# Scores of sparse attention from keys whose high and low halves are stacked on the partitions: two products a map in the place of three

## The chip, the cores and the metric

One Trainium2 chip, all 8 of its NeuronCores. Each core runs the same program on its own 64 of the 512 query positions. The metric is the device time in microseconds (us) of the slowest core, as a median over runs of the whole kernel. Below, PE is TensorE, PEld its weight loads, ACT is ScalarE, DVE is VectorE, POOL is GpSimd, and SP is SyncE, which issues the weight DMAs.

## What is computed

One layer of a decoder trunk at batch 1, 512 positions, width 1024. After an RMSNorm and one wide input projection there are three mixers, each gated and projected, merged, and added to the input. The change touches mixer B, native sparse attention, with 2 groups of 4 heads, head size 64. Cut to what matters:

```
kb, k_win, k_cmp = rms_norm(keys of each branch)            # one key head per group
sc = einsum('bghqd,bgnd->bghqn', qb, k_cmp) * scale         # 32 compressed keys
ss = einsum('bghqd,bgqnld->bghqnl', qb, kb) * scale         # selected blocks: with 8 blocks and top-k 16, all of them
sw = einsum('bghqd,bgkd->bghqk', qb, kw) * scale            # window of 512
out = g0 * softmax(sc) @ v_cmp + g1 * softmax(ss) @ v_slc + g2 * softmax(sw) @ v_win
```

The four heads of a group share that group's keys. Mixer A (differential attention) has four maps of its own kind and isn't changed.

## The kernel before

Everything sits in one function, `hybrid_trunk`. A text, `SCHEDULE` (L25), lists steps such as `sc 4` or `own bg.1`; each engine walks the whole list in that order and does its share of each step, with semaphores between the engines. So each engine's queue is in the order of the list, and an instruction that waits holds all behind it.

**Weights.** `STREAM` (L19) is 45 items of 1 MB; SP issues them into a ring of 7 slots (L455), each when its slot has been used. `own X` steps are the projections of the core's 64 queries out of this ring; `kv` and `cmp` steps are projections for all 512 positions.

**Precision.** Score products need more than one pass of the fast fp32r format. So a value is split into a high half (an ACT copy to fp32r) and a low half (value minus high half, `low`, L737, on DVE). `three` (L1074) then issues three matmuls: high x high, high x low, low x high.

**Layout of B before.** The 128 partitions hold group 0's 64 channels above group 1's. `Q_hi` and `Q_lo` hold, for each of 4 head indices, a block-diagonal matrix: head u of group 0 for 64 columns, head u of group 1 for the other 64, zeros elsewhere (the zeros by POOL, L474). Keys lie in `KB_hi` and `KB_lo` (branch, position). A map is one head index of both groups: 128 rows (2 heads x 64 queries) by 512 keys, from `three` and a bf16 mask product (L1189, L1190). There are 8 such maps, `sc 4` to `sc 11` (S: selected, W: window), and the compressed scores `csc` (L1191) do the same on 32 keys for 4 head indices.

**The steps around it.** In the list, from the first own product of B on:

- `qtr bq`: PE transposes the queries into the bank `tr_bank`; `qtd bq`: ACT copies them to `Q_hi` (L631, L632), then DVE makes `Q_lo` (L844, L845, seen as L738).
- behind that on DVE: the low half of `cmp 0` (L749), `kn sw 1` (L813, L817: normalises keys), the sum of `ks sw 3` (its square roots on POOL, L481, L482), `kn sw 2`, `kn sw 3`.
- `ktr sw 0`, for which PE waits on `kn sw 1`, transposes keys into the same `tr_bank`; `ktd sw 0`: ACT copies them to `KB_hi` (L624), DVE makes `KB_lo` (L839) and frees the bank.
- `ktr sw 1` on PE waits for that free bank; before it PE has `own aq.1` and `own bg.0`.
- behind `ktd sw 0` on DVE: `rdiag` (L798), three low halves of `cmp`, then `ktd sw 1`. `sc 4` on PE waits for `ktd sw 1` (L1185); before it PE has `ktr sw 1` and `cmp 0`.
- for each map: DVE takes the row maxima (`mx`, L890), ACT the exponentials with their sums (L669), DVE scales (`ps`, L900), PE transposes (`pt`), ACT copies (`ptd`, L682). All 8 maps of B use one PSUM bank, so `sc n+1` waits for the exponentials of `sc n` (L1184).
- `cmpd` (L920): DVE scales the compressed projections, behind `cmp 3` on PE and ahead of `mx 5` on DVE.
- `pv` (L1218, L1223): the maps times the values, into `oB`.

## Time and profile before

| | |
|---|---|
| median of 3 runs | 206.71 us (206.03 to 208.11) |
| the profiled execution's own time | 205.29 us |
| its span on the slowest core (core 4) | 203.7 us |
| spans of the eight cores | 201.6 to 203.7 us |
| mean granted TensorE clock | 0.990 (core 4) to 1.000 (core 7) |
| PE busy | 192.4 us (94% of the span) |
| DVE, ACT, POOL busy | 80.3, 68.7, 33.2 us |
| moved by DMA | 53.51 MB, mean 263 GB/s |

The ends of matmuls are modelled; the distance between the starts of two matmuls in a row is what one costs. "Idle before" is the time that an engine sat still ahead of an instruction, and "<-" names what ended it.

### The profile page before, as it was taken

How to read it: one execution, taken by the hardware profiler on the slowest of the kernel's cores; microseconds unless marked ns; L12 is line 12 of the kernel's file. 1: busy time of each engine (PE TensorE's matmuls, PEld its weight loads, DVE VectorE, ACT ScalarE, POOL GpSimd, SP SyncE). 2: the span in 40 equal slices, each digit the busy share in tenths (PEclk: the TensorE clock that was granted, in tenths of full speed). 3: DMA queues.
4: the chain of work that ended last, by engine and by line, in shares of the span. 5: the costliest groups of instructions: out<-in, count | busy, mean ns of one | idle time of the engine just before them, and what ended most of it. 6: DMA issues, size and time to landing. Idle time of an engine off the chain costs nothing.

```text
span 203.7 us, 3542 instructions; the slowest of 8 cores (201.6 to 203.7 us)
## 1 busy us (share of the span) xinstructions
PE 192.4 (94%) x1138; PEld 127.9 (63%) x1138; DVE 80.3 (39%) x167; ACT 68.7 (34%) x145; POOL 33.2 (16%) x53
## 2 busy tenths in 40 slices
PE   7999779899999999999999999999999999987893
PEld 7788558665678656564766755454746486872661
DVE  0557656267655756252222020464365101004301
ACT  3457801484134452430322354423523012211000
POOL 6100662562200040000000016143000000001000
PEclk9999996999999999999999999999999999999999
DMA  6999999999999509903999997999999994305942
GB/s 139 265 319 331 351 330 344 323 341 348 338 346 338 214 0 264 333 24 132 245 306 343 333 370 282 283 338 312 354 346 310 299 343 134 156 3 187 267 167 52
DMA packets 8258, 53.51 MB, mean 263 GB/s; under 512 B 944, under 2 KB 1200, under 8 KB 2224
## 3 DMA queue, kind: packets, MB, share of 16 engines
q1 hardware_dynamic: 7504, 50.39, 75.0%
q10 hardware_dynamic: 736, 2.88, 4.7%
q8 instruction: 10, 0.16, 0.3%
q14 instruction: 8, 0.07, 0.1%
HBM read 53.01 MB, written 0.26 MB: 262 GB/s over the span
## 4 chain that ended last, share of the span: by engine, by line
PE 80%; DMA 11%; SPq 2%; issue 2%; ACT 2%; DVE 1%; POOL 0%; DVEq 0%; ACTq 0%; POOLq 0%
DMA ring<-wst 11%; PE PS L1067 11%; PE PS L1075 8%; PE PS L1011 8%; PE PS L1077 8%; PE PS L1076 8%; PE PS L1235 7%; PE PS L1083 4%; PE PS L1016 4%; PE PS L1020 3%; PE PS L1205 2%; PE PS L1050 2%; PE PS L1218 2%; PE PS L1035 2%; PE PS L1030 2%
## 5 line engine op out<-in xcount | busy, mean ns | idle before, releaser
L1067 PE MATMUL PS<-ring,ho 128*64 128x512 f32 x96 | 22.9, 602 | 0.0
L1011 PE MATMUL PS<-ring,ho 128*64 128x256 f32 x160 | 19.0, 384 | 3.2 <-DMA ring<-wst 2.6
L481 POOL TENSOR_SCALAR st<-st 128x4 f32<-128x4 f32 (+3 forms) x12 | 3.2, 267 | 110.5 <-DVE st L806 63.1
L1075 PE MATMUL PS<-kv_hi,hT_hi 128*128 128x512 f32 x48 | 20.7, 431 | 0.0
L1076 PE MATMUL PS<-kv_lo,hT_hi 128*128 128x512 f32 x48 | 19.4, 405 | 0.0
L1077 PE MATMUL PS<-kv_hi,hT_lo 128*128 128x512 f32 x48 | 19.4, 404 | 0.0
L669 ACT ACTIVATE Pr<-PS,st 128x512 f32<-128x512 f32 x12 | 8.2, 687 | 29.3 <-DVE st L890 19.9
L1011 PEld LDWEIGHTS PS<-ring,ho 128*64 128x64 f32 x160 | 11.4, 137 | 10.0 <-issue 5.9
L1235 PE MATMUL PS<-WT,xn_sb 128*128 128x256 f32 x64 | 14.3, 382 | 0.0
L482 POOL TENSOR_TENSOR st<-st,half_pow 128x4 f32<-128x4 f32 (+3 forms) x12 | 14.0, 1168 | 1.8
L1235 PEld LDWEIGHTS PS<-WT,xn_sb 128*128 128x128 f32 x64 | 12.0, 190 | 3.2 <-issue 1.6
L890 DVE TENSOR_REDUCE st<-PS 128x1 f32<-128x512 f32 x12 | 8.3, 689 | 12.7 <-PE PS L1190 12.3
L738 DVE TENSOR_TENSOR kv_lo<-ring,kv_hi 128x512 fp32r<-128x512 f32 x12 | 8.1, 689 | 11.2 <-ACT kv_hi L562 11.1
L1067 PEld LDWEIGHTS PS<-ring,ho 128*64 128x64 f32 x96 | 6.1, 136 | 9.4 <-issue 8.9
L1077 PEld LDWEIGHTS PS<-kv_hi,hT_lo 128*128 128x128 f32 x48 | 9.3, 194 | 2.4
L1076 PEld LDWEIGHTS PS<-kv_lo,hT_hi 128*128 128x128 f32 x48 | 9.5, 197 | 2.0
L1075 PEld LDWEIGHTS PS<-kv_hi,hT_hi 128*128 128x128 f32 x48 | 9.5, 198 | 1.9
L744 DVE SCALAR_TENSOR_TENSOR hT_lo<-head,hT_hi 128x512 fp32r<-128x512 f32 x8 | 6.0, 750 | 10.8 <-ACT hT_hi L552 10.8
L603 ACT ACTIVATE PHT<-PS,head 128x256 f32<-128x256 f32 x8 | 3.8, 473 | 18.5 <-PE PS L1235 18.5
L806 DVE TENSOR_REDUCE st<-sqk 128x4 f32<-128x256 f32 (+1 forms) x10 | 5.2, 522 | 8.8 <-ACT sqk L595 8.7
L552 ACT ACTIVATE hT_hi<-head 128x512 fp32r<-128x512 f32 x8 | 5.7, 718 | 7.6 <-DMA head<-xs_b 3.1
L562 ACT ACTIVATE kv_hi<-ring 128x512 fp32r<-128x512 f32 x12 | 7.3, 624 | 2.5 <-PE PS L1077 2.4
(232 smaller groups left out, 323.6 us busy)
## 6 DMA issues: line engine op xcount, KB each, us to landing
ring<-wst SPq DMA_DIRECT2D x43, 1024.0 KB, 11.5
head<-xs_b SPq DMA_DIRECT2D x2, 1024.0 KB, 12.5
xn_sb<-xn ACTq DMA_DIRECT2D x2, 1024.0 KB, 15.1
head<-xs_a SPq DMA_DIRECT2D x3, 512.0 KB, 7.4
misc_sb<-misc SPq DMA_DIRECT2D x1, 928.0 KB, 16.1
late_sb<-late ACTq DMA_DIRECT2D x1, 384.0 KB, 9.4
head<-xh SPq DMA_DIRECT2D x1, 280.0 KB, 3.4
head<-swh SPq DMA_DIRECT2D x1, 256.0 KB, 3.9
```

Of the source, the lines that this page charges most:

```text
L482: return pool.tensor_tensor(dst, dst, half_pow[0:dst.shape[0], :].broadcast_to(list(dst.shape)), ALU.pow)
L669: act.activation(Pr[:, n % 2, :], map_bank(a), ACT.Exp, bias=negmax[:, n % 2:n % 2 + 1], accum_out=rowsum[:, n % 2:n % 2 + 1]).then_inc(ex ...
L738: return dve.tensor_tensor(dst, src, hi.bitcast(F32), ALU.subtract)
L890: dve.tensor_reduce(negmax[:, n % 2:n % 2 + 1], map_bank(a), AX.X, ALU.max, negate=True).then_inc(maxed, 1)
L1011: ins = pe.matmul(bank[rows_(m), 0:HB], ho[:, k, HALO:QH], w[:, o:o + HB], start=k == 0, stop=k == NK - 1)
L1016: ins = pe.matmul(bank[rows_(m), 0:HID], X[:, l, m, :], w[:, o:o + HID], start=l == 0, stop=l == LP - 1)
L1067: ins = pe.matmul(bank[rows_(n), :], ho[:, k, HALO:QH], w[:, o:o + BW], start=k == 0, stop=k == NK - 1)
L1075: pe.matmul(o, s[0], m[0], start=start, stop=False)
L1076: pe.matmul(o, s[0], m[1], start=False, stop=False)
L1077: return pe.matmul(o, s[1], m[0], start=False, stop=stop)
L1083: ins = pe.transpose(tr_bank[0:v.shape[1], i * n:(i + 1) * n], v, ident[0:n, 0:n])
L1235: ins = pe.matmul(wx_bank(a), xn[:, t, a * P:(a + 1) * P], WT[:, t, :, :].rearrange("p h q -> p (h q)"), start=t == 0, stop=t == NT - 1)
```

## The change

Keys of B go into one tile `KB`, where for each group the 128 partitions hold 64 channels of high halves and the same 64 channels of low halves. The queries are held twice, once on each half of the partitions, so that a product of depth 128 gives high x high + high x low at once, and one with `Q_lo` gives low x high + low x low. A map is now two heads of one group. The order of the steps in `SCHEDULE` isn't touched. The core of the diff, by engine.

Tiles and helpers:

```diff
-        KB_hi, KB_lo = sb("KB_hi", [P, 2, SEQ], F32R, early), sb("KB_lo", [P, 2, SEQ], F32R, early)
+        KB = sb("KB", [P, 2, G, SEQ], F32R, early)
...
-        KC_hi, KC_lo = sb("KC_hi", [P, CP], F32R), sb("KC_lo", [P, CP], F32R)
+        KC = sb("KC", [P, G, CP], F32R)
...
+        def rows_of(n):
+            return slice(n * DK, (n + 1) * DK)
+        def keys_of(n, g, t):
+            return KB[rows_of(n), :, g, 2 * t * P:2 * (t + 1) * P].rearrange("p b (t s) -> p t b s", t=2)
+        def queries_of(q, n, g):
+            return q[rows_of(n), AH + 2 * g:AH + 2 * g + 2, :]
```

POOL, the zeros, now for the four units of mixer A only:

```diff
-                link(pool.memset(q[0:Q, :, Q:2 * Q].bitcast(F32), 0.0))
-                link(pool.memset(q[Q:2 * Q, :, 0:Q].bitcast(F32), 0.0))
+                link(pool.memset(q[0:Q, 0:AH, Q:2 * Q].bitcast(F32), 0.0))
+                link(pool.memset(q[Q:2 * Q, 0:AH, 0:Q].bitcast(F32), 0.0))
```

ACT: `ktd sw`, `qtd` (the branch of `aq` stays two copies of 64x256), and `kctr`:

```diff
-                        act.activation(KB_hi[:, :, 2 * t * P:2 * (t + 1) * P].rearrange("p b (t s) -> p t b s", t=2),
-                                       tr_bank.rearrange("p (t b s) -> p t b s", t=2, b=2), ACT.Copy).then_inc(tr_hi, 1)
+                        for g in range(G):
+                            ins = act.activation(keys_of(g, g, t), tr_bank[rows_of(g), :].rearrange("p (t b s) -> p t b s", t=2, b=2), ACT.Copy)
+                        ins.then_inc(tr_hi, 1)
...
+                            for n in range(2):
+                                ins = act.activation(queries_of(Q_hi, n, g), tr_bank[rows_of(g), 0:HB].rearrange("p (j s) -> p j s", j=2), ACT.Copy)
+                        ins.then_inc(tr_hi, 1)
...
-                        ins = act.activation(KC_hi[g * DK:(g + 1) * DK, :], tr_bank[0:DK, g * CP:(g + 1) * CP], ACT.Copy)
+                    ins = act.activation(KC[rows_of(0), :, :], tr_bank[0:DK, 0:G * CP].rearrange("p (g b) -> p g b", g=G), ACT.Copy)
```

DVE: `ktd sw`, `qtd bq`, `kctr` and the drain of `pv`:

```diff
-                        lo, hi = (k[:, :, 2 * t * P:2 * (t + 1) * P].rearrange("p b (t s) -> p t b s", t=2) for k in (KB_lo, KB_hi))
-                        free_tr(low(lo, tr_bank.rearrange("p (t b s) -> p t b s", t=2, b=2), hi))
+                        for g in range(G):
+                            ins = low(keys_of(1 - g, g, t), tr_bank[rows_of(g), :].rearrange("p (t b s) -> p t b s", t=2, b=2), keys_of(g, g, t))
+                        free_tr(ins)
...
+                                ins = low(queries_of(Q_lo, n, g), tr_bank[rows_of(g), 0:HB].rearrange("p (j s) -> p j s", j=2), queries_of(Q_hi, g, g))
+                    free_tr(ins)
...
-                        r_ = slice(g * DK, (g + 1) * DK)
-                        ins = low(KC_lo[r_, :], tr_bank[0:DK, g * CP:(g + 1) * CP], KC_hi[r_, :])
+                    ins = low(KC[rows_of(1), :, :], tr_bank[0:DK, 0:G * CP].rearrange("p (g b) -> p g b", g=G), KC[rows_of(0), :, :])
...
-                        src = own_bank(a)[:, 0:HB].rearrange("p (a q) -> p a q", a=HPG)
+                        src, o = halves(own_bank(a)), four(oB[:, :, :])
                         if a == "pv0":
-                            link(dve.tensor_copy(oB[:, :, :], src))
+                            link(dve.tensor_copy(o, src))
                         else:
-                            link(dve.tensor_tensor(oB[:, :, :], oB[:, :, :], src, ALU.add))
+                            link(dve.tensor_tensor(o, o, src, ALU.add))
```

PE: the two products, the maps, the compressed scores, and `pv`, whose moving operand is now one run of 256 elements, before four runs of 64:

```diff
+            def both(o, u, k, stop):
+                pe.matmul(o, Q_hi[:, u, :], k, start=True, stop=False)
+                return pe.matmul(o, Q_lo[:, u, :], k, start=False, stop=stop)
...
-                    k = [v[:, uk, :] for v in ((KA_hi, KA_lo) if u == "A" else (KB_hi, KB_lo))]
-                    three(map_bank(a), (Q_hi[:, uq, :], Q_lo[:, uq, :]), k, True, False)
+                    if u == "A":
+                        three(map_bank(a), (Q_hi[:, uq, :], Q_lo[:, uq, :]), (KA_hi[:, uk, :], KA_lo[:, uk, :]), True, False)
+                    else:
+                        both(map_bank(a), uq, KB[:, uk, (uq - AH) // 2, :], False)
...
-                        three(o, (Q_hi[:, AH + u, :], Q_lo[:, AH + u, :]), (KC_hi[:, :], KC_lo[:, :]), True, False)
+                        both(o, AH + u, KC[:, u // 2, :], False)
...
-                                ins = pe.matmul(bank[rows_(g), 0:HB].rearrange("p (a q) -> p a q", a=HPG), vB[:, t, a, rows_(g)],
-                                                PT[:, t, :, rows_(g)], start=t == 0, stop=t == NT - 1)
+                                ins = pe.matmul(bank[rows_(g), 0:HB], vB[:, t, a, rows_(g)],
+                                                PT[:, t, 2 * g:2 * g + 2, :].rearrange("p j q -> p (j q)"), start=t == 0, stop=t == NT - 1)
```

Host: the gates' weights in the new order of heads:

```diff
+    bbg = widths["bbg"].reshape(D, G, 2, 2, 3).transpose(0, 2, 1, 3, 4).reshape(D, -1)
```

The tiles take as much room as before, and no DMA is changed.

## Rows read from the trace of the kernel before

**Rows 1.** The page, chain that ended last: shares of the span by engine.

```profile
PE 80%; DMA 11%; SPq 2%; issue 2%; ACT 2%; DVE 1%; POOL 0%; DVEq 0%; ACTq 0%; POOLq 0%
```

**Rows 2.** Waits of PE, 28.2 to 178 us: us in total, times, longest.

```profile
PE PS L1011 <- DMA ring<-wst: 1.1, 1, 1.1
PE PS L1011 <- DVEq L825: 0.5, 1, 0.5
PE PS L1243 <- ACT U L659: 0.5, 1, 0.5
```

**Rows 3.** Waits of the SP queue, 28 to 125 us, the longest.

```profile
SPq L449 <- DVE kv_lo L738: 38.3, 3, 16.4
```

**Rows 4.** Timeline of PE, map sc 7: start us, us, engine, line, what.

```profile
80.58 0.40 PE L1075 MATMUL PS<-KB_hi,Q_hi 128*128 128x512 f32 x1
...
81.28 0.39 PE L1190 MATMUL PS<-mask,identb 128*128 128x512 bf16 x1
```

**Rows 5.** Timeline of PE, compressed scores of one head index.

```profile
132.61 0.26 PE L1076 MATMUL PS<-KC_lo,Q_hi 128*128 128x32 f32 x1
...
132.83 0.19 PE L1197 MATMUL PS<-cmask,identb 128*128 128x32 bf16 x1
```

**Rows 6.** Timeline of all engines, 43 to 46.5 us: queries' halves, then keys.

```profile
43.32 0.38 ACT L632 ACTIVATE Q_hi<-PS 64x256 fp32r<-64x256 f32 x1
...
43.80 0.86 DVE L738 TENSOR_TENSOR Q_lo<-PS,Q_hi 64x256 fp32r<-64x256 f32 x2 [0.91 <-ACT Q_hi L632]
...
44.69 0.69 DVE L738 TENSOR_TENSOR kv_lo<-ring,kv_hi 128x512 fp32r<-128x512 f32 x1
...
45.82 0.43 DVE L817 TENSOR_TENSOR kn<-kn,kgain 128x256 f32<-128x256 f32 x1
...
46.47 0.42 PEld L1083 LDWEIGHTS PS<-ident,kn 128*128 128x128 f32 x4 [0.49 <-issue]
```

**Rows 7.** Timeline of all engines, 47 to 54 us: halves of the keys.

```profile
47.23 0.60 ACT L624 ACTIVATE KB_hi<-PS 128x512 fp32r<-128x512 f32 x1 [1.52 <-PE PS L1083]
...
49.39 0.69 DVE L738 TENSOR_TENSOR KB_lo<-PS,KB_hi 128x512 fp32r<-128x512 f32 x1
49.99 0.68 DVE L798 TENSOR_TENSOR Pr<-ident,st 128x512 f32<-128x512 f32 x1
...
50.66 0.42 PEld L1083 LDWEIGHTS PS<-ident,kn 128*128 128x128 f32 x4 [0.39 <-issue]
...
52.40 0.68 DVE L738 TENSOR_TENSOR KB_lo<-PS,KB_hi 128x512 fp32r<-128x512 f32 x1
...
53.92 0.40 PE L1075 MATMUL PS<-KB_hi,Q_hi 128*128 128x512 f32 x1
```

**Rows 8.** Groups of ACT by form: busy us, mean ns of one.

```profile
L687 ACT ACTIVATE T<-PS 32x128 f32<-32x128 f32 x4 | 1.1, 267 | 0.0
```

**Rows 9.** Groups of DVE by form, two that are near the new ones.

```profile
L920 DVE TENSOR_TENSOR T<-PS,rall 64x512 f32<-64x512 f32 x4 | 2.8, 688 | 0.4 <-DVE T L920 0.3
...
L942 DVE TENSOR_TENSOR T<-PS,st 128x128 f32<-128x128 f32 x1 | 0.3, 292 | 0.1
```

**Rows 10.** Timeline of all engines, 55 to 58 us: A's queries.

```profile
55.79 0.43 DVE L827 TENSOR_TENSOR zqa<-zqa,again 128x256 f32<-128x256 f32 x1 [0.20 <-DVE zqa L823]
...
57.68 0.44 PE L1083 MATMUL PS<-ident,zqa 128*128 128x128 f32 x2
```

**Rows 11.** Timeline of all engines at 72 us: the start of map sc 6.

```profile
71.92 0.19 ACT L669 ACTIVATION_READ_ACCUMULATOR Pr<-PS,st 128x1 f32 x1
...
72.17 0.40 PE L1077 MATMUL PS<-kv_hi,hT_lo 128*128 128x512 f32 x1
...
72.55 0.19 PEld L1075 LDWEIGHTS PS<-KB_hi,Q_hi 128*128 128x128 f32 x1 [0.42 <-issue]
```

**Rows 12.** Windows: engines' busy us (instructions), PEclk the granted clock, DMA share, GB/s.

```profile
32.70:35.60 2.90, 2.90 (x8) 2.32 (x9) 1.95 (x13) 0.74 (x3) 0.41 (x2) 0.50 1.04 356
...
188.00:201.00 13.00, 11.69 (x100) 7.69 (x100) 2.97 (x7) 0.77 (x2) 0.00 (x0) 1.00 0.57 182
```

More of the change, by code:

```diff
@@ L122, in hybrid_trunk @@
     hi_jobs = [s for s in tr_jobs if s[0] in ("ktr", "qtr", "kctr")]
-    units = [("A", h, h, h) for h in range(AH)] + [("S", a, AH + a, 0) for a in range(HPG)] + \
-            [("W", a, AH + a, 1) for a in range(HPG)]
+    units = [("A", h, h, h) for h in range(AH)] + [("S", u, AH + u, 0) for u in range(HPG)] + \
+            [("W", u, AH + u, 1) for u in range(HPG)]
     S0, W0 = AH, AH + HPG
@@ L628, in _ @@
                     wait_tr_made(act, job)
-                    u0 = 0 if a == "aq" else AH
-                    src = halves(tr_bank)
-                    act.activation(four(Q_hi[0:Q, u0:u0 + 4, 0:Q]), src[0:Q], ACT.Copy)
-                    act.activation(four(Q_hi[Q:2 * Q, u0:u0 + 4, Q:2 * Q]), src[Q:2 * Q], ACT.Copy).then_inc(tr_hi, 1)
+                    if a == "aq":
+                        src = halves(tr_bank)
+                        act.activation(four(Q_hi[0:Q, 0:AH, 0:Q]), src[0:Q], ACT.Copy)
+                        act.activation(four(Q_hi[Q:2 * Q, 0:AH, Q:2 * Q]), src[Q:2 * Q], ACT.Copy).then_inc(tr_hi, 1)
+                    else:
[3 more added lines that the diff above has]
+                        ins.then_inc(tr_hi, 1)
                 elif kind == "drain":
@@ L721, in _ @@
                     wait_tr_made(act, step)
-                    for g in range(G):
-                        ins = act.activation(KC_hi[g * DK:(g + 1) * DK, :], tr_bank[0:DK, g * CP:(g + 1) * CP], ACT.Copy)
+                    ins = act.activation(KC[rows_of(0), :, :], tr_bank[0:DK, 0:G * CP].rearrange("p (g b) -> p g b", g=G), ACT.Copy)
                     ins.then_inc(tr_hi, 1)
@@ L837, in _ @@
                         wait_hi(dve, job)
-                        lo, hi = (k[:, :, 2 * t * P:2 * (t + 1) * P].rearrange("p b (t s) -> p t b s", t=2) for k in (KB_lo, KB_hi))
-                        free_tr(low(lo, tr_bank.rearrange("p (t b s) -> p t b s", t=2, b=2), hi))
+                        for g in range(G):
+                            ins = low(keys_of(1 - g, g, t), tr_bank[rows_of(g), :].rearrange("p (t b s) -> p t b s", t=2, b=2), keys_of(g, g, t))
+                        free_tr(ins)
                 elif kind == "qtd":
                     wait_hi(dve, ("qtr", a))
-                    u0 = 0 if a == "aq" else AH
-                    src = halves(tr_bank)
-                    low(four(Q_lo[0:Q, u0:u0 + 4, 0:Q]), src[0:Q], four(Q_hi[0:Q, u0:u0 + 4, 0:Q]))
-                    free_tr(low(four(Q_lo[Q:2 * Q, u0:u0 + 4, Q:2 * Q]), src[Q:2 * Q], four(Q_hi[Q:2 * Q, u0:u0 + 4, Q:2 * Q])))
+                    if a == "aq":
+                        src = halves(tr_bank)
+                        low(four(Q_lo[0:Q, 0:AH, 0:Q]), src[0:Q], four(Q_hi[0:Q, 0:AH, 0:Q]))
+                        ins = low(four(Q_lo[Q:2 * Q, 0:AH, Q:2 * Q]), src[Q:2 * Q], four(Q_hi[Q:2 * Q, 0:AH, Q:2 * Q]))
+                    else:
+                        for g in range(G):
+                            for n in range(2):
+                                ins = low(queries_of(Q_lo, n, g), tr_bank[rows_of(g), 0:HB].rearrange("p (j s) -> p j s", j=2), queries_of(Q_hi, g, g))
+                    free_tr(ins)
                 elif kind == "ptd" and units[a][0] == "A":
@@ L933, in _ @@
                     wait_hi(dve, step)
-                    for g in range(G):
-                        r_ = slice(g * DK, (g + 1) * DK)
-                        ins = low(KC_lo[r_, :], tr_bank[0:DK, g * CP:(g + 1) * CP], KC_hi[r_, :])
+                    ins = low(KC[rows_of(1), :, :], tr_bank[0:DK, 0:G * CP].rearrange("p (g b) -> p g b", g=G), KC[rows_of(0), :, :])
                     free_tr(ins)
@@ L1187, in _ @@
                     pe.wait_ge(dve_consts, 1)
-                    k = [v[:, uk, :] for v in ((KA_hi, KA_lo) if u == "A" else (KB_hi, KB_lo))]
-                    three(map_bank(a), (Q_hi[:, uq, :], Q_lo[:, uq, :]), k, True, False)
+                    if u == "A":
+                        three(map_bank(a), (Q_hi[:, uq, :], Q_lo[:, uq, :]), (KA_hi[:, uk, :], KA_lo[:, uk, :]), True, False)
+                    else:
+                        both(map_bank(a), uq, KB[:, uk, (uq - AH) // 2, :], False)
                     pe.matmul(map_bank(a), identb[:, :], mask[:, :], start=False, stop=True).then_inc(scores, 1)
@@ L1222, in _ @@
                         for g in range(G):
-                            ins = pe.matmul(bank[rows_(g), 0:HB].rearrange("p (a q) -> p a q", a=HPG), Vrep[:, rows_(g)],
-                                            PTc[:, :, rows_(g)], start=True, stop=True)
+                            ins = pe.matmul(bank[rows_(g), 0:HB], Vrep[:, rows_(g)],
+                                            PTc[:, 2 * g:2 * g + 2, :].rearrange("p j q -> p (j q)"), start=True, stop=True)
                     ins.then_inc(small_made, 1)
@@ L1332 @@
                      "wst": wst,
-                     "misc": np.concatenate([columns(padded[:, c * q:c * q + q + HALO]), columns(widths["bbg"]),
+                     "misc": np.concatenate([columns(padded[:, c * q:c * q + q + HALO]), columns(bbg),
                                              np.broadcast_to(rows, (P, rows.size)), w2], axis=1),
```

## The prediction, as put on record before the changed kernel was run

> **What bounds the kernel now.** I read the chain of work that ended last first. It is PE for four fifths of the span [rows 1], so the next question is what PE waits for, and when. In the list of PE's waits, taken between the last wait for early weights and the last map work, there are three of 1.1, 0.5 and 0.5 us in 150 us [rows 2]. The reader is to see that from 28 us to 178 us PE hardly ever stands still: a matmul taken away there is time won, and a wait put in there is time lost, one for one. The 1.1 us wait for weights is at 28 us, ahead of all that the change touches. Behind it the weight queue waits for its slots, up to 16.4 us at a time [rows 3], so the weights are ahead of PE and not the bound.
>
> The list of waits leaves out short ones, so I then read the timeline of all engines around the places where the new code has more instructions. That is where the forecast is made.
>
> **What is removed.** In a map the starts of four matmuls lie 0.70 us apart over three steps, 0.233 us each [rows 4]. Each of the 8 maps loses one: 8 x 0.233 = 1.87 us. In the compressed scores two steps take 0.22 us, 0.11 each [rows 5]; 4 head indices lose one each: 0.44 us. Together 2.31 us, all of it on PE.
>
> **What costs nothing.** The copies and low halves of the compressed keys go from two to one; PE has other work while they run, so I count neither gain nor cost. The zeros of POOL are halved, at the very start, when nothing waits for them. The matmuls of `pv` stream as many elements as before, in one run in the place of four; I take no change (bounds: none either way, as their pace is not a matter of waiting). The drain of `pv` into `oB` has the same size. Weight loads are as many as matmuls, and hidden behind them.
>
> **What is added: the queries.** ACT made the high halves in two copies of 64x256: 42.93 to 43.70 us, 0.385 each [rows 6], the first starting 0.39 ahead of the second. Now there are four of 64x128. The nearest row is a copy from PSUM of 32x128, 0.267 us each in a run of four [rows 8]: 1.08 in the place of 0.77, +0.31. DVE starts the low halves only after the last copy, and they took 0.89 us, from 43.80 to the next start at 44.69 [rows 6]. Four of 64x128 have a near row of 0.292 for 128x128 [rows 9]: 1.20, +0.31. So everything behind on DVE is 0.62 late. Next behind it are the low half of `cmp 0` and `kn sw 1`, whose last instruction ended at 45.82 + 0.43 = 46.25. PE's transposes of `ktr sw 0` wait for it: their weight load starts at 46.47, 0.22 after it [rows 6], while the load had sat idle. The list of waits doesn't show it, but PE was already waiting here. There is no slack: **stall 1 is 0.62 us**. Bounds: nothing, if halving the columns halves the time; or a full 64x256 each, 4 x 0.385 and 4 x 0.44, which is +0.77 and +0.87, 1.64 together. I take the value near the rows with 128 columns.
>
> The Trainium skill (ScalarE: Activation LUTs, What ACT_TABLE_LOAD costs) says that an ACTIVATE with immediate operands takes 186 ns + 0.833 ns an element and that neighbours overlap by about 93 ns. By that, as an estimate, the four copies would take 0.89 us, stall 1 would be 0.43 and the kernel 0.19 us faster than my sum. The trace speaks for no overlap here: the two copies to different halves of the partitions start a full copy apart.
>
> **What is added: the keys.** The high and low halves of 128x512 become two of 64x512 each. Half the partitions don't make it shorter: a subtraction's near kin of 64x512 takes 0.688 us [rows 9], the old one of 128x512 took 0.69, and 0.60 from start to start [rows 7]. ACT: two copies of 0.60. For the first pair of key tiles ACT starts at 47.23 + 0.62 and is done by 49.05, ahead of DVE, so it is hidden. DVE starts at 49.39 + 0.62 = 50.01 and ends two subtractions later at 51.39. PE's next transposes want to start at 50.66 + 0.62 = 51.28, and the bank is free for them at 51.39 + 0.22 = 51.61: **stall 2 is 0.33 us**. Before, the bank was free at 50.08, 0.58 ahead of need.
>
> DVE goes on with `rdiag` at 51.40 and not 49.99, 1.41 late, then three low halves, and comes to the second pair at 52.40 + 1.41 = 53.81. It ends at 55.19. (ACT's two copies for it start about 0.76 after the transposes, at 52.37, and end at 53.57, in time.) `sc 4` can start at 55.41. PE wants it at 53.92 + 0.62 + 0.33 = 54.87: **stall 3 is 0.54 us**. Lower bound for stalls 2 and 3: nothing, if a half tile costs half. The row of 64x512 stands against that, so the value taken is also the upper end.
>
> The sum of the stalls is 1.49 us. Is anything late after them? DVE is 2.2 late with A's queries (two more subtractions, 0.62, and the pushed waits), which ended at 55.79 + 0.43 = 56.22; that gives 58.4, and PE, at 57.68 [rows 10] plus 1.49 less the first 0.23, wants them at 58.9. It holds, by 0.3. The maxima and exponentials of the first map have many microseconds.
>
> **One saving is lost again.** `sc 6` stood behind a wait too: PE's work before it ended at 72.17 + 0.23 = 72.40, the weight load came at 72.55, after the exponentials of `sc 5` had ended at 72.11 [rows 11]. Those hang on DVE's scaling of the compressed projections, which starts when PE ends `cmp 3`. The matmul saved in `sc 5` lies between `cmp 3` and `sc 6`, so PE only waits longer: 0.23 us of the 2.31 don't count.
>
> **Sum.** 2.31 - 0.23 - 1.49 = 0.59 us won. The profiled execution took 205.29 us; it would take 204.7. The median of the runs lies 1.42 above that execution, and I take the difference as the same for the changed kernel: 206.71 - 0.59 = 206.1 us.
>
> **The rivals.**
>
> *The stalls don't happen.* If short instructions on half the partitions cost half, the gain is the whole 2.31 us: 204.4 us. For it: nothing but the slack that DVE has elsewhere. Against it: the row of 64x512 [rows 9], and that PE's wait at 46.47 has no slack. Between, with one of the stalls or two absent, lie 204.9 to 205.7.
>
> *The clock falls.* PE gets three new pauses within 9 us. Where PE had been waiting and then ran many matmuls of few columns, the granted clock was 0.50 (1.2 GHz) for 2.9 us [rows 12], in which half of the work is lost, 1.45 us. If that came once more, it would be 206.71 - 0.59 + 1.45 = 207.6 us, slower than before. It decides from 1.2 us at the low clock on. Against it: at the end of the kernel PE is busy for 11.69 of 13 us, with pauses as long, and the clock is granted in full [rows 12]. The Trainium skill (TensorE: Matmul & The Clock Gate, Part 1) has it that the throttled clock is the default and that activity lifts it, which speaks for this rival; this trace shows both outcomes.
>
> *Dearer splits.* With the upper bounds for the queries stall 1 is 1.64 and the kernel is 0.43 slower than before, 207.1 us. It turns slower where the four copies and four subtractions cost over 1.21 more than the old ones.
>
> *The gain is there but PE then waits for weights or for ACT.* 206.7 us, no change. Against it the 16.4 us that the weight queue waits for slots [rows 3].
>
> **How the numbers follow.** My forecast, two thirds of the gain given back in early stalls: 0.62. All stalls absent, 204.4: 0.12. One or two absent, about 205.3: 0.10. Clock, 207.6: 0.06. Dearer splits, 207.1: 0.05. Gain eaten later, 206.7: 0.05. The range 204.5 to 207.5 leaves out the first rival and part of the clock's, under 2 in 10. A difference of 1% (2.07 us) is about what a measurement of this kernel can tell from no change. Only the first rival passes it, at 2.31 us, and barely: faster 0.13. Slower by over 1% needs two of the bad cases at once: 0.03. Within 1%: 0.84.
>
> **What would show it.** Right: two matmuls and a mask in each map, 0.23 us apart; four copies of about 0.27 and four subtractions of about 0.29 for the queries, with no overlap; the weight load of `ktr sw 0` 0.6 later behind `kn sw 1`, that of `ktr sw 1` right behind the second low half of the keys, and `sc 4` right behind the fourth, half a microsecond after `cmp 0` is done; then PE dense, with a wait at `sc 6` that has grown to about 0.4. Wrong: no idle PE between 46 and 56 us; a granted clock below 0.9 there; half tiles that take 0.35; new waits of PE for the ring; or a span that moves by more than the starts of `sc 4` and of the compressed scores do together.

## The result, and the profile after it

| | before | changed |
|---|---|---|
| median of the runs | 206.34 us (205.68 to 208.11, 6 runs) | 228.92 us (228.71 to 229.12, 6 runs) |
| ratio of the changed kernel to before | | 1.1082 (95% interval 1.1014 to 1.1149) |
| the profiled execution's slowest core | 203.7 us, clock 0.990 | 227.3 us, clock 0.869 |

The forecast was 206.1 us. The first view is the list of the cores, of the changed kernel:

```profile
core 0: 227.3 us, clock 0.869
core 1: 227.1 us, clock 0.861
core 2: 203.9 us, clock 1.000
core 3: 206.8 us, clock 0.983
core 4: 226.3 us, clock 0.867
core 5: 227.0 us, clock 0.868
core 6: 205.1 us, clock 0.990
core 7: 203.0 us, clock 1.000
```

Two kinds of cores run the same program. Cores 2, 3, 6 and 7 end at 203.0 to 206.8 us, where those of before ended at 201.6 to 203.7; the pairs (0, 1) and (4, 5) end some 23 us later, at a lower granted clock. From here on "fallen" is a core, or an execution with a pair, at a clock under 0.9. So there are two questions: when does the clock fall, and what does the change do where it doesn't.

The windows of core 0 of the changed kernel (columns as in [rows 12], the third from the end is the granted clock):

```profile
53.00:53.30 0.30, 0.30 (x5) 0.30 (x4) 0.30 (x1) 0.00 (x0) 0.00 (x0) 1.00 1.07 328
53.30:53.60 0.30, 0.30 (x4) 0.26 (x3) 0.30 (x2) 0.03 (x1) 0.00 (x0) 0.84 1.00 355
53.60:60.00 6.40, 6.01 (x25) 3.60 (x25) 4.28 (x8) 2.14 (x4) 1.49 (x3) 0.81 0.99 328
...
210.00:212.00 2.00, 1.12 (x8) 0.53 (x8) 1.22 (x2) 0.38 (x1) 0.00 (x0) 0.81 1.16 299
...
213.00:220.00 7.00, 6.38 (x57) 4.12 (x53) 1.69 (x4) 0.77 (x2) 0.00 (x0) 1.00 0.74 224
```

The clock is full until 53.3 us, 0.81 from 53.6 to 212 us, and then full again. That is 159 us at 0.81. The timeline of PE on the same core shows what it was doing there:

```profile
48.42 0.63 PE L1110 MATMUL PS<-ident,kn 128*128 128x128 f32 x4 [1.72 <-DVE kn L835]
...
52.85 0.63 PE L1110 MATMUL PS<-ident,kn 128*128 128x128 f32 x4 [0.20 <-DVE KB L756]
...
53.23 0.51 PE L1097 MATMUL PS<-hT_hi,kv_hi 128*128 128x512 f32 x1
53.57 0.43 PE L1098 MATMUL PS<-hT_lo,kv_hi 128*128 128x512 f32 x1
53.83 0.43 PE L1099 MATMUL PS<-hT_hi,kv_lo 128*128 128x512 f32 x1
```

These are the matmuls of `cmp 0`, which the change doesn't touch; their starts lie 0.26 us apart, against 0.233 in [rows 4]. The first new product comes only at `sc 4`. What is new ahead of the fall are the pauses in the brackets: 1.72 us before `ktr sw 0` and 0.20 before `ktr sw 1`.

What 0.81 costs is read by landmarks, counted from each core's own start of `qtr bq`, so that early differences between the cores drop out. `sc 4` starts 14.36 us after it on core 0 and on core 7 alike; the first transposed product of the last stage (`av`) starts after 159.05 us on core 0 and 137.75 on core 7. So up to `av` the fall costs 21.3 us, all of it behind `sc 4`. From `av` to the end of the span core 0 takes 25.6 us and core 7 24.3, another 1.3: 22.6 us in all. What the change costs with the clock up, core 7 shows; it comes on top. (The medians lie only 22.6 us apart; the slowest core of before, at a clock of 0.990, is itself 1.8 us longer than its core 7.)

PE's waits on core 7 of the changed kernel, 28 to 178 us, as in [rows 2]:

```profile
PE PS L1110 <- DVE kn L835: 1.7, 1, 1.7
...
PE PS L1103 <- DVE KB L756: 0.8, 1, 0.8
...
PE PS L1110 <- DVE KB L756: 0.2, 1, 0.2
```

These are the three stalls that the prediction spoke of. The timeline of all engines on core 7 shows what they stand behind; it answers to [rows 6, 7]:

```profile
41.44 1.55 ACT L650 ACTIVATE Q_hi<-PS 64x256 fp32r<-64x256 f32 x4
...
43.09 1.73 DVE L756 TENSOR_TENSOR Q_lo<-PS,Q_hi 64x256 fp32r<-64x256 f32 x4 [1.74 <-ACT Q_hi L650]
...
45.99 0.42 DVE L835 TENSOR_TENSOR kn<-kn,kgain 128x256 f32<-128x256 f32 x1
...
46.67 0.63 PE L1110 MATMUL PS<-ident,kn 128*128 128x128 f32 x4 [1.72 <-DVE kn L835]
...
49.56 1.39 DVE L756 TENSOR_TENSOR KB<-PS,KB 64x512 fp32r<-64x512 f32 x2
...
51.10 0.63 PE L1110 MATMUL PS<-ident,kn 128*128 128x128 f32 x4 [0.20 <-DVE KB L756]
...
51.59 1.90 DVE L756 TENSOR_TENSOR kv_lo<-ring,kv_hi 128x512 fp32r<-128x512 f32 x3
...
53.52 1.39 DVE L756 TENSOR_TENSOR KB<-PS,KB 64x512 fp32r<-64x512 f32 x2
...
55.27 0.47 PE L1103 MATMUL PS<-KB,Q_hi 128*128 128x512 f32 x1 [0.78 <-DVE KB L756]
```

The first two rows hold the term that was mis-sized. The four copies and the four subtractions of the queries have 256 columns each, not 128, and take 1.55 and 1.73 us where two took 0.77 and 0.86 before. Three subtractions on all 128 partitions take 1.90, two on 64 take 1.39: 0.63 against 0.69 each, so half the partitions save nothing.

PE of core 7 in map `sc 7`, at `sc 6`, and in one head index of the compressed scores, as in [rows 4, 11, 5]:

```profile
81.55 0.40 PE L1103 MATMUL PS<-KB,Q_hi 128*128 128x512 f32 x1
81.79 0.39 PE L1104 MATMUL PS<-KB,Q_lo 128*128 128x512 f32 x1
82.02 0.39 PE L1219 MATMUL PS<-mask,identb 128*128 128x512 bf16 x1
...
73.78 0.48 PE L1103 MATMUL PS<-KB,Q_hi 128*128 128x512 f32 x1 [0.24 <-issue]
...
132.56 0.26 PE L1103 MATMUL PS<-KC,Q_hi 128*128 128x32 f32 x1
132.68 0.26 PE L1104 MATMUL PS<-KC,Q_lo 128*128 128x32 f32 x1
132.79 0.19 PE L1226 MATMUL PS<-cmask,identb 128*128 128x32 bf16 x1
```

Two products and a mask, 0.235 us apart, so one matmul of 0.233 is gone in each map; a wait at `sc 6` has opened.

The ledger by landmarks, in us after `qtr bq`, with the clock up except for core 0 of the changed kernel (`best_again` is a run of the kernel `best`, explained below):

| | before, core 7 | changed, core 7 | difference | changed, core 0 (fallen) | `best_again`, core 4 |
|---|---|---|---|---|---|
| `ktr sw 0` | 4.10 | 5.76 | +1.66 | 5.76 | 4.19 |
| `ktr sw 1` | 8.26 | 10.19 | +1.93 | 10.19 | 8.38 |
| `sc 4` | 11.52 | 14.36 | +2.84 | 14.36 | 13.61 |
| `sc 5` | 23.81 | 26.50 | +2.69 | 28.43 | 23.76 |
| `sc 6` | 30.18 | 32.87 | +2.69 | 35.33 | 31.69 |
| `sc 7` | 38.18 | 40.64 | +2.46 | 44.33 | 37.76 |
| compressed scores | 90.10 | 91.39 | +1.29 | 103.83 | 88.50 |
| their end | 91.61 | 92.45 | +0.84 | 105.08 | 89.57 |
| `av` | 136.91 | 137.75 | +0.84 | 159.05 | 134.84 |

So with the clock up the stalls cost 2.84 us, the removed matmuls give 2.00 back, and the changed kernel is 0.84 us slower, not 0.6 faster.

### The profile page after: what moved, and what is told of

Same layout as the page of the kernel before. It is cut to its first block, busy times and chain, and to the rows that moved or that the text cites. A ratio compares the mean times of both kernels' runs of the same rounds, so it can differ in the third digit from the quotient of the medians.

```text
span 227.3 us, 3524 instructions; the slowest of 8 cores (203.0 to 227.3 us)
## 1 busy us (share of the span) xinstructions
PE 213.2 (94%) x1126; PEld 138.0 (61%) x1126; DVE 82.7 (36%) x170; ACT 71.0 (31%) x148; POOL 32.5 (14%) x53
## 3 DMA queue, kind: packets, MB, share of 16 engines
q10 hardware_dynamic: 736, 2.88, 4.1%
## 4 chain that ended last, share of the span: by engine, by line
PE 74%; DMA 10%; DVE 4%; issue 4%; ACT 2%; SPq 2%; POOL 1%; DVEq 0%; ACTq 0%; POOLq 0%
PE PS L1089 12%; DMA ring<-wst 10%; PE PS L1264 8%; PE PS L1097 6%; PE PS L1098 6%; PE PS L1099 6%; PE PS L1033 5%; PE PS L1110 4%; PE PS L1057 4%; PE PS L1038 4%; PE PS L1042 4%; PE PS L1234 2%; PE PS L1247 2%; PE PS L1052 2%; PE PS L1072 2%
## 5 line engine op out<-in xcount | busy, mean ns | idle before, releaser
L1089 PE MATMUL PS<-ring,ho 128*64 128x512 f32 x96 | 27.6, 708 | 0.0
L1033 PE MATMUL PS<-ring,ho 128*64 128x256 f32 x160 | 20.2, 401 | 3.8 <-DMA ring<-wst 3.0
L1097 PE MATMUL PS<-kv_hi,hT_hi 128*128 128x512 f32 x48 | 21.4, 446 | 0.2 <-issue 0.2
L1098 PE MATMUL PS<-kv_lo,hT_hi 128*128 128x512 f32 x48 | 20.2, 421 | 0.0
L1099 PE MATMUL PS<-kv_hi,hT_lo 128*128 128x512 f32 x48 | 20.2, 421 | 0.0
L1033 PEld LDWEIGHTS PS<-ring,ho 128*64 128x64 f32 x160 | 11.8, 142 | 11.5 <-issue 6.9
L1264 PE MATMUL PS<-WT,xn_sb 128*128 128x256 f32 x64 | 17.4, 440 | 0.0
L1264 PEld LDWEIGHTS PS<-WT,xn_sb 128*128 128x128 f32 x64 | 14.0, 222 | 4.4 <-issue 2.0
L1089 PEld LDWEIGHTS PS<-ring,ho 128*64 128x64 f32 x96 | 6.9, 154 | 11.7 <-issue 11.1
L1038 PE MATMUL PS<-ring,X 128*64 128x256 f32 x64 | 9.2, 439 | 0.0
L1042 PE MATMUL PS<-ring,ho 128*80 128x512 f32 x16 | 8.8, 702 | 0.0
## 6 DMA issues: line engine op xcount, KB each, us to landing
head<-xs_b SPq DMA_DIRECT2D x2, 1024.0 KB, 14.3
```

What stands on the lines that cost most here:

```text
L1033: ins = pe.matmul(bank[rows_(m), 0:HB], ho[:, k, HALO:QH], w[:, o:o + HB], start=k == 0, stop=k == NK - 1)
L1038: ins = pe.matmul(bank[rows_(m), 0:HID], X[:, l, m, :], w[:, o:o + HID], start=l == 0, stop=l == LP - 1)
L1042: ins = pe.matmul(bank[0:QH, :], ho[:, k, :], w[:, o:o + BW], start=k == 0, stop=k == NK - 1)
L1089: ins = pe.matmul(bank[rows_(n), :], ho[:, k, HALO:QH], w[:, o:o + BW], start=k == 0, stop=k == NK - 1)
L1097: pe.matmul(o, s[0], m[0], start=start, stop=False)
L1098: pe.matmul(o, s[0], m[1], start=False, stop=False)
```

## The experiments

The experiments ran in six sittings on four chips, each with runs of the kernel before on the same chip. A ratio compares executions in which no core fell, unless it says otherwise.

**What the copies and subtractions cost by themselves.** `old_q` is the kernel before with the extra copies and subtractions of the queries alone, and `old_q_k` has those of the keys too. The products stay three a map.

```diff
+                    if a == "bq":
+                        for n in range(2):
+                            act.activation(four(junk[n * Q:(n + 1) * Q]), src[n * Q:(n + 1) * Q], ACT.Copy)
...
+                        for g in range(G):
+                            r_ = slice(g * DK, (g + 1) * DK)
+                            ins = low(lo[r_], tr_bank[r_, :].rearrange("p (t b s) -> p t b s", t=2, b=2), hi[r_])
```

> The kernel before with the extra query copies alone: one pause of PE of 1.7 us ahead of the first key transposes, keys as before. Theory P: the one long pause is enough for a granted clock of 0.81, about 228 us. Theory P2 (the last, short pause right ahead of the dense stretch is what counts): clock 0.99 and 206.3 + 1.6 = 207.9 us. Theory D: also 207.9 us.

> The kernel before, with its three products and block-diagonal queries, but with the copies of the changed kernel: for the B queries ACT makes four copies of 64x256 and DVE four subtractions (two of each into a spare tile), and each pair of key tiles is copied and subtracted in two halves of 64 partitions. Theory P (pauses): PE waits 1.7 us ahead of the first key transposes, 0.2 us ahead of the second and 0.7 us ahead of sc 4, and the granted clock then falls to 0.81 on some cores at about 53 us for 155 us, so the slowest core takes about 228 us. Theory D (the new products, on queries without zeros, load TensorE more): the clock stays at 0.99 to 1.00 and the kernel takes 206.3 + 1.6 + 0.2 + 0.7 = 208.8 us.

Measured: `old_q` 1.0069 (1.0045 to 1.0094), with the pause of 1.72 us alone, and `old_q_k` 1.0138 (1.009 to 1.0186), with the changed kernel's pauses of 1.72, 0.20 and 0.78 us. Theory P's fall to some 228 us did not come: none of the 4 executions of `old_q_k` fell, and of the 10 of `old_q` one did, at 226.4 us, as 4 of 20 of before did. So in this sitting the pauses drew no late fall; whether the changed kernel would have fallen in it isn't known. By the ledger `old_q_k` stands 2.88 us behind before at `av` (139.79 against 136.91). Less the 2.00 that the products save, that is the 0.84 of the changed kernel. So the new instructions of ACT and DVE are the whole loss with the clock up.

**Filling the long pause.** `new_fill` is the changed kernel with eight matmuls ahead of `ktr sw 0`, whose results nobody reads (the trace shows 16, 1.90 us together).

```diff
+                        if t == 0:
+                            wait_copied(pe, "sw", 3)
+                            for i in range(NFILL):
+                                for m in range(2):
+                                    pe.matmul(PS[rows_(m), 3, 0:HB], ho[:, i % NK, HALO:QH], hT_hi[:, i % NK, 0:HB].bitcast(F32), start=True, stop=True)
```

> The changed kernel with the 1.7 us pause ahead of the first key transposes filled by 8 matmuls of 128x64 by 128x256 into a free PSUM bank (their result isn't used). The timing of all else stays the same within 0.3 us, and the pauses of 0.2 and 0.4 to 0.8 us stay. Theory P (PE's own idleness ahead of the dense stretch sets off the fall): clock 0.99 to 1.00, about 207.5 us. Theory E (it is the coincidence of PE with the busier ACT and DVE, or where the steps of the eight cores come to lie): the clock falls to 0.81 all the same, about 228 us.

Measured: 1.0023 (0.9996 to 1.0049); 2 of 10 executions fell, at 224.5 and 225.5 us, as 4 of 20 of before did. The changed kernel didn't run in that sitting, so it told nothing yet of the fall; it was repeated below.

**Avoiding the copies.** `new_dup_order` lets DVE write each query twice in one multiplication of 128x512. Four transposes then bring both copies, and one copy and one subtraction of 128x512 do for four each. It also moves `ktd sw 1` and `qs aq` ahead of two splits in the list. `new_dup` has the first part alone, and `new_order` is the changed kernel with the second part alone.

```diff
-                            for n in range(2):
-                                ins = act.activation(queries_of(Q_hi, n, g), tr_bank[rows_of(g), 0:HB].rearrange("p (j s) -> p j s", j=2), ACT.Copy)
+                        act.activation(Q_hi[:, AH:AH + HPG, :], tr_bank.rearrange("p (u s) -> p u s", u=HPG), ACT.Copy).then_inc(tr_hi, 1)
...
+                        link(dve.tensor_tensor(zqb[:, :].rearrange("p (h r d) -> p h r d", r=2, d=DK), src.unsqueeze(2).broadcast_to([P, 4, 2, DK]),
+                                               bc(rk[:, j % 4, 0:4], [P, 4, 2, DK]), ALU.mult))
```

> The changed kernel with the pauses taken out: DVE writes the normalised B queries twice side by side (64x... to 128x512), PE transposes four blocks of 128, so ACT and DVE then make the halves in one instruction of 128x512 each; in the list, ktd sw 1 and qs aq come ahead of split cmp 2 and split cmp 3. The two products a map stay. Theory P: no pause over 0.3 us between 43 and 56 us, clock 0.99 to 1.00, and 206.3 - 2.1 + 0.2 (two more transposes) = 204.4 us, with up to 0.4 left of the wait at sc 4. Theory D: the clock still falls to 0.81 and the kernel takes about 225 us.

> The changed kernel with one change to the list: ktd sw 1 and qs aq come ahead of split cmp 2 and split cmp 3. The pause of 1.72 us ahead of the first key transposes and that of 0.20 ahead of the second stay; the one of 0.78 ahead of sc 4 goes to about 0.4, where ACT's two copies are what is late. Where the clock stays up it takes 0.4 us less than the changed kernel.

> The changed kernel with the queries written twice by DVE and nothing else: the list is that of the kernel before. The pause of 1.72 us goes, that of 0.2 goes or stays within 0.1, and that ahead of sc 4 stays at 0.5 to 0.8. Expected 206.7 - 1.7 + 0.2 = 205.2 us, a ratio of 0.994. If the copies of the queries were not what cost the time, it stays at 206.7.

Measured: `new_dup_order` 0.993 (0.991 to 0.9949), `new_dup` 0.9943 (0.9907 to 0.9979), `new_order` 1.0069 (1.0035 to 1.0104), beside 1.0048 (1.0023 to 1.0074) for the unchanged one in the same sitting (`after_again`). The doubled writing is the gain; moving two steps wins nothing that can be measured (in `new_dup_order`, core 0, a pause of 0.38 us is left at `sc 4` and one of 0.33 opens at `qtr aq`). Two of the 5 executions of `new_dup_order` fell, to 223.5 and 224.1 us, though the long pause is gone from it: a fall can come without it, and the next experiments tell the kinds apart. The timeline of all engines, core 0 of a later run of the same kernel, `new_dup_again`:

```profile
39.63 0.68 DVE L842 TENSOR_TENSOR zqb<-PS,st 128x512 f32<-128x512 f32 x1
...
43.30 0.60 ACT L648 ACTIVATE Q_hi<-PS 128x512 fp32r<-128x512 f32 x1 [0.51 <-PE PS L1109]
...
44.00 0.69 DVE L753 TENSOR_TENSOR Q_lo<-PS,Q_hi 128x512 fp32r<-128x512 f32 x1 [1.22 <-ACT Q_hi L648]
...
46.73 0.66 PE L1109 MATMUL PS<-ident,kn 128*128 128x128 f32 x4
...
55.00 0.47 PE L1102 MATMUL PS<-KB,Q_hi 128*128 128x512 f32 x1 [0.66 <-DVE KB L753]
```

1.55 has become 0.60 and 1.73 has become 0.69, the transposes of `ktr sw 0` wait for nobody, and one pause of 0.66 us is left.

**Is it the sitting?** `after_again` and `after_third` are the changed kernel once more, in two sittings.

> The changed kernel as it is, run beside others in one sitting. In the comparison on record every execution had at least two cores at a granted clock of 0.86 over the span; in the sitting of the first four experiments the kernel before fell in 4 of 20 executions, and kernels with the same pauses in 1 of 14. Theory K (the changed kernel itself makes the fall certain): all its executions again take about 228 us. Theory C (the fall is a matter of the chip and the sitting, and comes to any of these kernels in part of the executions): most executions stay at 0.98 to 1.00, and take 206.3 - 2.08 + (1.72 - 0.14) + 0.20 + 0.78 = 206.8 us.

> The changed kernel as it is, with many executions beside the kernel before in one sitting. In the last sitting the clock fell to 0.81 on at least one pair of cores in 5 of its 8 executions and in 10 of 17 of the kernel before. Theory C (chip and sitting): the shares of the two kernels are alike again, and where the clock stays up the ratio is 1.002 to 1.007. Theory K (the changed kernel draws the fall): its share is clearly higher than that of the kernel before.

Measured: 5 of 8 and 5 of 7 executions fell, but to 222.5 to 224.8 us, not 229; and of before 10 of 17 and 7 of 24 fell too, all but one (234.3) to 224.6 to 226.4. By the two theories of the expectations that speaks for the sitting and against the change, and it was not the last word. Every other kernel of these sittings did the same (5 of 6, 7 of 12, 8 of 13, 3 of 7, 7 of 12). A trace of one such fall is the profiled execution of `new_order`, core 4, in windows:

```profile
14.00:15.00 1.00, 1.00 (x6) 0.81 (x5) 0.00 (x0) 0.21 (x1) 0.00 (x0) 0.87 1.00 328
15.00:16.00 1.00, 1.00 (x5) 0.85 (x4) 0.39 (x1) 1.00 (x3) 0.00 (x0) 0.81 1.02 319
...
170.00:175.00 5.00, 5.00 (x28) 3.17 (x27) 2.13 (x6) 1.56 (x4) 0.00 (x0) 0.87 1.00 313
175.00:180.00 5.00, 5.00 (x32) 2.84 (x32) 1.50 (x4) 0.00 (x0) 0.00 (x0) 1.00 0.82 254
```

It falls at about 14.3 us, in the early `kv sw` steps, long before any changed code, and is back at full clock some 159 us later. So there is an early fall, which strikes any kernel in some sittings, and a late one at 53 us. They are told apart by the trace, and for executions without one by their time: up to 227.1 us against 227.7 to 232.8. A third kind, 233.2 to 236.1 us, shows a mean clock of 0.81 to 0.84 on a pair over the whole span; no trace of one was taken.

**Best of both.** `best` is `new_dup_order` with `own bg.1` ahead of `sc 4`, `cmp 1` ahead of `qtr aq` and `own cg.1` ahead of `sc 6`, so that PE has work at each wait. `old_list` is the kernel before with this list alone.

```diff
-    rdiag, split cmp 1, cmp 0, split cmp 2, split cmp 3, ktd sw 1, qs aq, sc 4, rrow, qn aq, gates, mx 4, split ak 0, own bg.1, qtr aq, ps 4,
-    cmp 1, cmp 2, split ak 1, cmp 3, sc 5, own cg.0, pt 4, gate ag, drain bg, kv ak 0, split ak 2, sc 6, qtd aq, cmpd 0, cmpd 1, gate bg,
-    own cg.1, own mg0.0,
+    rdiag, split cmp 1, cmp 0, ktd sw 1, qs aq, split cmp 2, split cmp 3, own bg.1, sc 4, rrow, qn aq, gates, mx 4, split ak 0, cmp 1, qtr aq, ps 4,
+    cmp 2, split ak 1, cmp 3, sc 5, own cg.0, pt 4, gate ag, drain bg, kv ak 0, split ak 2, own cg.1, sc 6, qtd aq, cmpd 0, cmpd 1, gate bg,
+    own mg0.0,
```

> The two products with B's queries written twice by DVE (copies and subtractions of 128x512, one each) and a list in which ktd sw 1 and qs aq come ahead of two splits, own bg.1 ahead of sc 4, cmp 1 ahead of qtr aq, and own cg.1 ahead of sc 6. By the theory that the lost time is PE's waiting in these three places: no pause of PE over 0.2 us between 43 and 75 us, and 206.3 - 2.31 - 0.19 (the old wait at sc 6) + 0.22 (two more transposes) = 204.0 us where the clock stays up. By the rival that the list was as it is because something else would wait: 205 us or more.

> The best version once more, with more executions: two products, queries written twice, the list with the covers. Expected 204.0 us where the clock stays up, ratio 0.989 to the kernel before, and 2.1 us less than the changed kernel of this sitting less a few tenths.

> The kernel before with its three products and its copies, and only the list of the best version: ktd sw 1 and qs aq ahead of two splits, own bg.1 ahead of sc 4, cmp 1 ahead of qtr aq, own cg.1 ahead of sc 6. The only waits that it can take away are the 0.14 us ahead of the first key transposes (not touched) and the 0.18 at sc 6. Expected 206.2 - 0.2 = 206.0 us, a ratio of 0.999. If the list is what makes the best version fast and not the products, it is 204.2 us, 0.990.

Measured: `best` fell early in 5 of 6 executions and gave no ratio; the sixth took 203.74 us. `best_again` gave 0.9917 (0.9886 to 0.9947), 203.76 us at the median. `old_list` gave 1.001 (0.9964 to 1.0055), so the list is worth nothing without the saved matmuls. `best` beats both kernels: it lies 2.07 us under before at `av` (counted from `qtr bq`, so without DVE's doubled multiplication, which lies ahead of it).

**Does the change draw the late fall?** `before_self` is the kernel before, unchanged; `after_fourth` is the changed kernel, in the same sitting.

> The kernel before, unchanged, handed in as if it were a changed one. Theory C (the fall to 0.81 doesn't depend on the kernel): it falls about as often as the changed kernel in the same sitting, and its share doesn't differ from that of the comparison's own executions of the kernel before. Theory H (the place that a kernel has in the sitting matters): it falls more often than the comparison's own executions of the same code. Theory K (the changed kernel draws the fall): it falls as seldom as those and clearly less often than the changed kernel. With the clock up: ratio 1.000 within 0.003.

> The changed kernel, unchanged, in the same sitting as the kernel before handed in twice. With the clock up 0.9 us slower than the kernel before (ratio 1.0045), as the marks of TensorE's work on cores at full clock show. Theory K: falls in most executions, the kernel before in few. Theories C and H: falls about as often as the unchanged kernel that is handed in beside it.

Measured: `before_self` 1.0006 (0.9978 to 1.0035), no fall in 12. `after_fourth` fell in 12 of 14, all to 227.7 to 229.2 us; the two others give 1.0055 (0.9998 to 1.0113). Of before's 23 executions beside them two fell: one to 236.1, and one to 229.4, which by its time is a late fall without any long pause. So in this sitting the change does draw it, though it isn't the only way to it.

**Which part draws it?** In the last large sitting four kernels ran side by side: the changed one, `old_q_k` again (all the pauses, old products), `new_fill` again (long pause filled) and `new_dup` again (no long pause).

> The changed kernel unchanged, as this sitting's yardstick. Both theories: with the clock up it stands 0.9 us over the kernel before (ratio 1.0045). Theory A (the pauses of TensorE between 48 and 57 us draw the fall of the clock at the first of the comparison's matmuls): most of its executions lie at 228 to 229 us, the kernel before at 206. Theory B (the fall is the sitting's, and strikes every kernel alike): as many of its executions fall as of the kernel before.

> The kernel before with the changed kernel's copies and subtractions (the same pauses of 1.72, 0.20 and 0.8 us) and its own three products a map. Clock up: 208.9 us (ratio 1.014). Theory A: it falls as often as the changed kernel does, to some 230 us. Theory A2 (it is the new products or their tiles, not the pauses, that draw the fall): it does not fall where the changed kernel does. Theory B: like the kernel before.

> The changed kernel with eight extra matmuls (results unused, zeroed again by the start of the next) in the pause of 1.7 us ahead of the first key transposes; the pauses of 0.20 and 0.8 us stay. Clock up: 206.5 us or 1 per cent more. Theory A with the long pause as cause: it falls no more often than the kernel before. Theory A with the last pauses as cause: it falls like the changed kernel. Theory B: like the kernel before.

> The new products with each query written twice by the vector engine ahead of its transposes, so that one copy and one subtraction of 128 rows replace the four copies of 64 rows: one pause of 0.65 us is left. All theories with the clock up: ratio 0.994, 204.5 us. Theory A: no fall at 53 us. Theory A2: it falls as often as the changed kernel. Theory B: like the kernel before.

| | executions | fell late | fell otherwise | ratio |
|---|---|---|---|---|
| before | 23 | 0 | 1 (233.6 us) | |
| changed | 6 | 5 (227.9 to 229.3) | 0 | none; the sixth took 208.3 us |
| all pauses, old products | 6 | 6 (230.6 to 232.8) | 0 | 1.1246 (1.12 to 1.1292), fallen |
| changed, long pause filled | 12 | 0 | 3 (233.7 to 234.8) | 1.0043 (1.0017 to 1.007) |
| changed, no long pause | 12 | 0 | 0 | 0.9945 (0.9909 to 0.9981) |

The "fell otherwise" executions are of the third kind, with one or two pairs at a mean clock of 0.81 to 0.84, so low nearly throughout. Over the six sittings before did this in 5 of 118 executions and the kernel with the filler in 3 of 22, all three in this sitting, so the filler may add some. The cores of the profiled execution with all pauses and the old products:

```profile
core 0: 228.5 us, clock 0.869
...
core 2: 227.7 us, clock 0.868
...
core 4: 229.7 us, clock 0.862
...
core 6: 229.2 us, clock 0.869
```

All eight fell; one core of each pair is shown. Core 0 in windows, and its pauses:

```profile
52.00:52.50 0.50, 0.50 (x5) 0.45 (x4) 0.50 (x2) 0.14 (x1) 0.00 (x0) 0.91 0.94 344
52.50:60.00 7.50, 7.09 (x33) 4.25 (x32) 4.92 (x11) 2.03 (x4) 1.48 (x3) 0.81 1.00 359
```

```profile
47.21 0.63 PE L1096 MATMUL PS<-ident,kn 128*128 128x128 f32 x4 [1.72 <-DVE kn L824]
51.63 0.63 PE L1096 MATMUL PS<-ident,kn 128*128 128x128 f32 x4 [0.20 <-DVE KB_lo L745]
```

The same fall at the same place, without one new product. The kernel with the filler, core 0, keeps the later pauses:

```profile
44.50 1.90 PE L1200 MATMUL PS<-hT_hi,ho 128*64 128x256 f32 x16
50.81 0.63 PE L1111 MATMUL PS<-ident,kn 128*128 128x128 f32 x4 [0.20 <-DVE KB L757]
54.98 0.47 PE L1104 MATMUL PS<-KB,Q_hi 128*128 128x512 f32 x1 [0.77 <-DVE KB L757]
```

Its pauses of 0.20 and 0.77 us are there and the late fall isn't. So what draws the late falls of this sitting is the pause of 1.72 us: 11 of 12 executions with it fell late, 0 of 24 of the two kernels without it. It isn't the stacked products or the changed tiles, which `old_pauses_again` doesn't have, and the extra instructions of ACT and DVE and the two later pauses aren't enough, as the filler leaves them as they are.

**Is the long pause enough alone?** One run more had `old_q` again, which has this pause and no 0.20 after it.

> The kernel before with only the extra copies and subtractions of the queries: the pause of 1.72 us, none after it, its own three products a map and its own keys. Clock up: 207.5 us (ratio 1.007). If the long pause is enough by itself to draw the fall at 53 us, most executions lie near 229 us and the kernel before stays at 206. If the short pauses after it are needed too, it falls no more often than the kernel before. As the only kernel of its sitting it can't rule the fall out if none comes, since not every sitting shows it.

Measured: 1.0064 (1.0042 to 1.0086). One of 6 fell, early by its time (225.7 us), and 3 of 11 of before. No late fall came, but nothing in this sitting showed that one would have come with all the pauses, so this stays open.

## Why the prediction was wrong

**The clock.** This is the step that failed. The sum has no term for a lower clock, and the rival "the clock falls" named the trigger, new pauses of PE, but sized it wrongly: I took a fall to 0.50 for 2.9 us, at 1.45 us, from [rows 12], and gave it 0.06. What came, at the place where I had named it as a sign of being wrong (a clock below 0.9 between 46 and 56 us), was 0.81 for 159 us, at 22.6 us. The argument against it was that pauses as long at the kernel's end leave the clock up [rows 12]. The longest pause of that stretch, on core 4 of before, is this one:

```profile
188.11 3.67 PE L1043 MATMUL PS<-ring,oA 128*64 128x256 f32 x32 [0.79 <-ACT oA L701]
```

It is as long as the stall of 0.62 us that I expected, and under half of the pause of 1.72 us that came; and behind it the kernel ends within some 16 us, where the new pause stands right ahead of some 130 us in which PE hardly ever waits [rows 2]. Which of the two differences matters wasn't tried by itself. Nothing in the profile before showed a clock of 0.81, and so I put no price on one.

The Trainium skill (TensorE: Matmul & The Clock Gate, Part 1) tells of this level: a peak-current limiter takes a whole die to 13/16 of full speed once three of its cores run dense matmuls. The level agrees, 0.81. The extent doesn't: here pairs fell, (0, 1) and (4, 5), while the other two cores of each die ran the same dense work at 0.98 to 1.00. Nor does the occasion: eight cores of before run it too, at 0.98 and more in most executions.

**The queries.** Stall 1 was put at 0.62 us and measured 1.66. The failed step is "four of 64x128": each instruction writes two blocks of 128 columns (a block is two heads of 64 queries), so it has 256 columns, as the slice of `HB` columns in the diff says. The upper bound, 1.64, was the value, but by luck: I gave it for the case that 128 columns cost as much as 256, and never asked whether the columns are halved at all. The 1.04 us between them are more than the 0.84 by which the changed kernel is slower with the clock up. The Trainium skill (ScalarE: Activation LUTs, What ACT_TABLE_LOAD costs), whose overlap of neighbours I had weighed, is not borne out for these copies: four in 1.55 us are 0.39 each, a full duration.

**The keys.** Stall 2 was put at 0.33 and measured 0.27. Stall 3 was put at 0.54 and measured 0.91. Its two subtractions took 1.39 as predicted (1.38). Of the 0.37, 0.11 is the weight load of `sc 4`, which came 0.33 us after DVE's end where I took 0.22 (rows of core 7: 53.52 + 1.39 = 54.91, and the load at 55.24); 0.15 is DVE coming to the second pair later than my sum (12.61 us after `qtr bq`; my sum gives 11.42, and 1.04 for stall 1), 0.06 is what stall 2 fell short, and the last 0.05 is rounding and my taking the weight load of `sc 4` for its first matmul.

**The savings.** These held. The six maps behind `sc 6`, from `sc 6` to the compressed scores, win 2.69 - 1.29 = 1.40 us, which is 6 x 0.233. The compressed scores win 0.45 (predicted 0.44). The saving of `sc 5` is lost at `sc 6` as predicted: the difference is 2.69 at both. Only `sc 4` gave 0.15 in the place of 0.23. Together 2.00, where 2.31 - 0.23 = 2.08 was predicted.

**The cost of half tiles** was right too, by its row [rows 9]. The Trainium skill (VectorE: DVE Perf Modes, Two Vector instructions with no wait between them) says that an instruction that starts in another group of 32 partitions than the one before is held until that one is finished. The trace agrees: the halves lie a full 0.43 and 0.69 us apart, while subtractions on all partitions follow each other after 0.60 to 0.63.

With the clock up, then, the forecast's sum missed by 0.59 + 0.84 = 1.4 us, nearly all in stall 1 and stall 3, and such executions measure 1.0048. What made 206 into 229 was the clock.

## What to carry to other kernels

Splitting a copy over halves of the partitions costs a full instruction for each half, so doubling data is done where it is one instruction: here one multiplication that writes each query twice turned a loss into 0.8% won with a list that fits it. Read the free size of each new instruction from its slice before pricing it. And a pause of TensorE right ahead of a long dense stretch is not worth its microseconds alone: in three of the sittings here it drew a fall of the clock that cost 22.6 us, thirteen times as much. Look at the clock of every core, not of the median, and remove the pause; filling it stopped the late falls here too (0 of 12), but left 3 of 12 executions low throughout.

## What the hardware showed that was not expected

- A granted clock of 0.81 that comes to pairs of cores, (0, 1), (2, 3), (4, 5) or (6, 7), one to four of them, and stays 159 to 161 us in every trace of it, whether it begins at 14.3 or at 51 to 53 us; the two cores of a pair show the same length to a hundredth. Matmuls of 512 columns start 0.26 us apart in it and 0.233 at full clock.
- The late fall takes both cores of a pair within some 0.2 us, each counted from its own first instruction, though they don't run in step. In the nine pairs traced it comes from 0.1 us ahead of to 0.5 us behind the start of `cmp 0` on the one that is ahead, 4.7 to 5.3 us after that core ended its pause of 1.72 us, wherever the other one is. In the changed kernel core 4 started `cmp 0` at 52.01 us and fell at 52.5; core 5 fell at 52.3, and its own `cmp 0` began only at 53.03. In `old_pauses_again` core 7 started it at 51.60, and core 6 fell at about 52.1, ahead of its own `ktr sw 1` at 52.34; cores 4 and 5 fell at 52.9 and 52.7, ahead of `cmp 0` on both (53.06 and 53.14). So the matmuls of `cmp 0` aren't what sets it off. That something which the two cores share sets the clock of both is what this looks like; it wasn't tried by itself.
- How often it comes hangs on chip and sitting as much as on the kernel: the changed kernel fell late in 24 of 27 executions of three sittings (7 of 7 on record, 12 of 14, 5 of 6) and never late in 15 of two others, where 10 of the 15 and 16 of before's 41 fell early. One and the same chip gave a sitting of each kind. What makes a sitting of the one kind or the other wasn't tried.
